# A decoder layer with an expert gather: seven places in the ring of gathered rows in place of eight

**Profile.** One profiled execution on the slowest core, in us unless ns is written; L12 is line 12 of the kernel. 1 busy time (PEld: TensorE's weight loads), 2 busy tenths in 40 slices (PEclk: granted clock), 3 DMA queues, 4 the chain that ended last, 5 costly groups with the idle time before them and its releaser, 6 DMA issues.

```text
span 3098.8 us, 53627 instructions
## 1 busy us (share of the span) xinstructions
PE 2349.9 (76%) x21008; PEld 942.9 (30%) x21008; DVE 2211.9 (71%) x5406; ACT 973.3 (31%) x2519; POOL 1312.7 (42%) x1143
## 2 busy tenths in 40 slices
PE   8999998688778887668877767587678676668656
PEld 4643333234333333224432122132222121222112
DVE  1586777678877878666677666687878777877775
ACT  1432332334534535113322222132323232223222
POOL 1134444334434344356555544343444444444442
PEclk9999999789899898878878888688898887888777
DMA  7699999999999999999999999999999999999997
GB/s 279 252 420 421 419 412 417 418 417 388 416 417 407 419 391 401 411 418 417 416 418 406 417 413 414 419 400 420 418 415 404 420 414 421 407 420 410 420 418 312
DMA packets 199140, 1250.66 MB, mean 404 GB/s; under 512 B 23872, under 2 KB 27480, under 8 KB 58336
## 3 DMA queue, kind: packets, MB, share of 16 engines
q0 software_dynamic: 159808, 1133.76, 89.0%
q1 hardware_dynamic: 37644, 113.19, 9.4%
q10 hardware_dynamic: 1436, 0.29, 0.0%
HBM read 1218.68 MB, written 28.65 MB: 403 GB/s over the span
## 4 chain that ended last, share of the span: by engine, by line
DMA 30%; PE 15%; DVE 7%; POOL 3%; issue 3%; DVEq 2%; ACT 2%; another core or an unknown queue 0%; POOLq 0%; ACTq 0%
DMA ring<-in_uv,idx 30%; PE sc L1101 7%; DVE ring L2042 4%; POOL ring L2289 3%; PE sc L1134 2%; PE route L1076 2%; PE sc L1103 1%; ACT diag L1528 1%; DVEq L2052 1%; POOL front L2305 1%; PE sc L955 0%; ACT hgelu L1523 0%; PE work L1122 0%; DVE front L2142 0%; PE sc L769 0%
## 5 line engine op out<-in xcount | busy, mean ns | idle before, releaser
L2289 POOL DMA_INDIRECT ring<-in_uv,idx x1056 | 1234.7, 1169 | 1616.2 <-PE sc L1103 1411.8
L2042 DVE CUSTOM_DVE_ANT_0 ring<-ring,xn_cur 128x1024 f32<-128x1024 f32 x1056 | 1281.9, 1223 | 642.4 <-DMA ring<-in_uv,idx 614.2
L1101 PE MATMUL sc<-ring,diag 32*32 32x512 f32 x8192 | 1242.0, 722 | 621.9 <-ACT diag L1528 561.8
L1103 PE MATMUL sc<-ring,diag 32*32 32x512 f32 x8192 | 1245.5, 722 | 0.2 <-issue 0.2
L1101 PEld LDWEIGHTS sc<-ring,diag 32*32 32x32 f32 x8192 | 275.6, 118 | 1398.4 <-ACT diag L1528 940.0
L1523 ACT ACTIVATE hgelu<-hdot 128x2 f32<-128x2 f32 x528 | 107.5, 204 | 1813.1 <-DVE hdot L2042 1749.0
L1528 ACT ACTIVATE diag<-gate_d,hgelu 128x32 f32<-128x32 f32 x1056 | 281.8, 314 | 21.2
L1103 PEld LDWEIGHTS sc<-ring,diag 32*32 32x32 f32 x8192 | 277.2, 118 | 9.2 <-issue 7.5
L629 PE MATMUL sc<-big,front 128*128 128x512 f32 x384 | 176.8, 603 | 0.7 <-issue 0.7
L1523 ACT ACT_TABLE_LOAD x129 | 165.5, 1283 | 2.3
L1076 PE MATMUL route<-big,xnT 128*128 128x256 f32 x592 | 141.6, 393 | 0.7 <-issue 0.7
(11 more groups left out here) (341 smaller groups left out, 2345.7 us busy)
## 6 DMA issues: line engine op xcount, KB each, us to landing
front<-wqk_scratch SPq DMA_DIRECT2D x18, 1024.0 KB
ring<-in_uv,idx POOLq DMA_INDIRECT x1056
big<-in_w_in SPq DMA_DIRECT2D x8, 1024.0 KB, 16.3
wqk_scratch<-front SPq DMA_DIRECT2D x8, 1024.0 KB, 7.0
big<-wqk_scratch SPq DMA_DIRECT2D x8, 1024.0 KB, 19.6
ring<-in_wq_t POOLq DMA_DIRECT2D x10, 512.0 KB, 13.7
x_a<-x_scratch SPq DMA_DIRECT2D x9, 512.0 KB
front<-in_x SPq DMA_DIRECT2D x8, 512.0 KB
```

The lines of the kernel that those rows point to most:

```text
L1101: pe.matmul(sc[own, 0, :], diag[own, r, :], uv_rows[own, place, D:D + W4], start=opens_sum, stop=closes).then_inc(row_added[r], 1)
L1103: pe.matmul(sc[other, 1, :], diag[own, r, :], uv_rows[own, place, D + W4:2 * D], start=opens_sum, stop=closes).then_inc(row_added[r], 1)
L2042: dve.tensor_tensor_reduce(uv_rows[:, row_of(k), 0:D], uv_rows[:, row_of(k), 0:D], xn_cur[:, :], 1.0, 0.0, ALU.mult, ALU.add, hdot[:, n % ...
L2289: pool.indirect_dma_start(uv_rows[:, row_of(k), :], None, uv, bass.IndirectOffsetOnAxis(ap=idx[:, n % PH, j:j + 1], axis=0)).then_inc(row_ ...
```

**Old kernel.**

| | us |
|---|---|
| median of three timed executions | 3102.7 |
| span of the profiled execution | 3098.8 |
| TensorE matmul busy | 2349.9 (76%) |
| VectorE busy | 2211.9 (71%) |
| GpSimd busy | 1312.7 (42%) |
| ScalarE busy | 973.3 (31%) |
| gathers of expert rows | 1,056 (first issue 137.8, last 3065.1) |
| granted TensorE clock, mean | 0.864 |

**Reference program.**

```python
def _peer_block(xb, wq, sub_keys, u_tab, v_tab):
    T = xb.shape[0]
    q = (xb @ wq).reshape(T, PEER_HEADS, 2, PEER_HALF)
    s = jnp.einsum('thpd,hpkd->thpk', q, sub_keys).astype(jnp.float32)
    s1, i1 = lax.top_k(s[:, :, 0], PEER_TOPK)
    s2, i2 = lax.top_k(s[:, :, 1], PEER_TOPK)
    cand = (s1[..., :, None] + s2[..., None, :]).reshape(T, PEER_HEADS, PEER_TOPK * PEER_TOPK)
    cidx = (i1[..., :, None] * PEER_KEYS + i2[..., None, :]).reshape(T, PEER_HEADS, PEER_TOPK * PEER_TOPK)
    top, sel = lax.top_k(cand, PEER_TOPK)
    idx = jnp.take_along_axis(cidx, sel, axis=-1)
    gate = jax.nn.softmax(top, axis=-1)
    u = u_tab[idx]
    h = jax.nn.gelu(jnp.einsum('td,thkd->thk', xb, u).astype(jnp.float32), approximate=False)
    v = v_tab[idx]
    return jnp.einsum('thk,thkd->td', (gate * h).astype(xb.dtype), v)
```

**Change tried.** The ring has seven places. The memory of eight places stays laid out, and the eighth (place 4) is not used; the wait of the eighth gather for the stores of the early projections, which read that memory, is gone. `ROWS` maps gathers to places in turn; the counts of the semaphores `row_added` are worked out for a number of gathers that seven does not divide.

```diff
--- before.py
+++ after.py
@@ -31,7 +31,7 @@
 LAM_INIT = 0.2
 SCALE = QK ** -0.5
 FMAX = -3.0e38
-RING = 8
+RING, PLACES = 7, 8
 QUADS = 4
 PAIRS = TOPK // 2
 SUMS = 2 * QUADS
@@ -270,8 +270,8 @@
         big_a, ring_a, fr = big[:, :], ring[:, :], front[:, :]
 
 
-        uv_rows = cut(ring_a, 0, RING, 2 * D)
-        ROWS = (5, 6, 7, 2, 3, 0, 1, 4)
+        uv_rows = cut(ring_a, 0, PLACES, 2 * D)
+        ROWS = (5, 6, 7, 2, 3, 0, 1)
 
         def row_of(k):
 
@@ -553,8 +553,11 @@
 
         def added(k):
 
-            prompt = min(k, N0 * TOPK) // RING
-            return SUMS * prompt + QUADS * (k // RING - prompt)
+            return sum(SUMS if u < N0 * TOPK else QUADS for u in range(k % RING, k, RING))
+
+        def added_by(r, k):
+
+            return added(k + (r - k) % RING)
 
         def stored(o, t):
 
@@ -2101,7 +2104,7 @@
                 if t > KEPT:
                     dve.wait_ge(x2_in, 16 * X2_LOADS[t])
                 for r in range(RING):
-                    dve.wait_ge(row_added[r], added((t + 1) * PH * TOPK))
+                    dve.wait_ge(row_added[r], added_by(r, (t + 1) * PH * TOPK))
                 dve.tensor_tensor(x2[:, 0:W4], x2[:, 0:W4], sc[:, 0, :], ALU.add).then_inc(x2_ready, 1)
                 for m in range(QUADS):
                     own, other = slice(m * NS, (m + 1) * NS), slice((m ^ 1) * NS, ((m ^ 1) + 1) * NS)
@@ -2155,7 +2158,7 @@
                 for q in range(QUADS):
                     dve.tensor_copy(g_fin_s[group[q], :], g_fin[group[q], quarter[q]])
                 for r in range(RING):
-                    dve.wait_ge(row_added[r], added(NN * TOPK))
+                    dve.wait_ge(row_added[r], added_by(r, NN * TOPK))
                 dve.tensor_tensor(x2_s, x2_s, sc[:, 0, 0:D // QUADS], ALU.add).then_inc(x2_ready, 1)
                 dve.drain()
                 dve.tensor_tensor_reduce(junk_s, x2_s, x2_s, 1.0, 0.0, ALU.mult, ALU.add, gst[:, NS2:NS2 + 1]
@@ -2281,9 +2284,6 @@
                     pool.wait_ge(ready[S0], filled(S0, ("out", EARLY - 1, 0)))
                 if k == ROWS.index(0):
                     pool.wait_ge(ready[S1], filled(S1, ("out", EARLY - 1, 1)))
-                if k == RING - 1:
-                    for o in range(1, 4):
-                        pool.wait_ge(qkuv_out[o], 16 * stored(o, EARLY - 1))
                 if k >= RING:
                     pool.wait_ge(row_added[k % RING], added(k))
                 pool.indirect_dma_start(uv_rows[:, row_of(k), :], None, uv,
```

**Effect.** The kernel now needs 0.91% more time.

With seven places the kernel took 3131.56 us (median of 4 executions, 3128.79 to 3132.59), against 3103.62 us for eight places on the same chip: a ratio of 1.0091, 95% interval [1.0079, 1.0104], or 27.9 us more. The profiled execution took 3128.79 us and spans 3126.7 us; the mean granted clock of TensorE is 0.863 (0.864 before), so the clock is no part of this.

A forecast was written before the change was run, and what follows sets the result against it. The prediction took the DMA engines to bound the kernel from about 160 to 3065 us. Nine dips of 2.5 us gave 22 us, less where weight loads fill in: 3102.7 + 18 = 3121 us, range 3105 to 3155 us.

The forecast's parts named there:

- What bounds the kernel: From about 160 to 3065 us the DMA engines bound the kernel, at about 417 GB/s.
- The mechanism, one gather less to live on while the consumers stall: In long consumer stalls the DMA queue, one gather shorter, runs dry 2.5 us earlier; over the run 22 us.
- The size of one dip, one gather or 2.5 us: At each dip of the DMA share, the engines run dry earlier by one gather's transfer, 2.5 us.
- A full DMA share as a sign that nothing can be lost: Outside the dips the DMA engines stay full with seven places, so the change is worth nothing there.
- about nine dips: Places over the whole run where the DMA share falls in consumer stalls; 9 x 2.5 = 22 us.
- the 22 us: Over the whole run, the loss from dips before any deduction for weight loads: 9 x 2.5 = 22 us.
- weight loads would fill in: In the dips, weight loads use some of the idle DMA time, so the loss is less than 22 us.
- the steady part: The stretches where the DMA engines stay full; there the change is worth nothing.
- A gather lands at the median 14.8 us: Gathers land 14.8 us after issue, mostly queueing; with seven places this should fall to about 12 us.
- In a long stall GpSimd waited up to 13.2 us: Longest GpSimd wait, 13.2 us, read as a consumer stall in which the DMA queue runs dry.
- The store wait of the eighth gather brings nothing: At the eighth gather, dropping this wait gains nothing, since the engines are full from 150 us on.
- The way to the other side, loads that land sooner with fewer gathers ahead of them, so that the stalls go: Weight and activation loads land sooner, so consumers' stalls and dips go: about 3093 us; chance of faster by over 0.2%: 0.07.

**Why the time rose by 28 us and was forecast to rise by 18.**

The forecast was 3121 us, with 3105 to 3155 us as its range; it came out at 3131.56 us.

**What bounds the kernel: right.** It said that the DMA engines do, at about 417 GB/s. Between 1200 and 2000 us they moved 415 GB/s with eight places and 413 with seven, and from the 385th to the 641st gather the delay grew by 2.5 us only.

**The mechanism, one gather less to live on while the consumers stall: right, and the main cause.** A kernel that keeps eight places in memory, and only lets no more than seven be in use, took 3130.55 us, against 3131.56 us for seven places and 3103.6 us for eight. So it is the number of gathers that may be under way, not the ring of odd length, not the place left out, not the smaller set of diagonals. With six in use (and a wait more in each gather) it took 3272.9 us, so an even number is no help. With seven in use only in 23 of the 66 rounds of 16 gathers, those around the points where the queue had nearly emptied before, it took 3121.6 us: about two thirds of the loss from a third of the gathers. At 700 us in the trace, where no place came free for some 10 us in both kernels, the delay of the dots grew from 3.1 us to 5.9 us in one stall.

**The size of one dip, one gather or 2.5 us: about right.** In the trace of the kernel with seven places the dots fell back by 2.8 us at 700 us, by 3.3 us at 920, by 3.6 us at 1100 and by 2.7 us at 2360. These are single executions: in the trace of the kernel with seven of eight places in use the same four read 2.5, 3.6, 2.1 and nothing. By the Trainium skill (page "DMA: Bandwidth & Descriptors", section "Anatomy of one DMA — SWDGE (gpsimd) path") a transfer takes about 2.0 us plus its bytes over 436 GB/s, which would be 4.4 us for one gather alone, an estimate from that page; the trace has 5.9 us as the shortest time from an issue to its dot with seven places, in which the issue itself and any wait for VectorE are contained, so it only bounds the transfer from above.

**A full DMA share as a sign that nothing can be lost: the step that failed.** The forecast multiplied 2.5 us by about nine dips that the DMA share of the kernel before showed, took 4 of the 22 us off because weight loads would fill in, and put the steady part, where the engines "stay full", at nothing. That part is not nothing. Up to 676 us the kernel before has no stretch of 20 us with a share under 0.99, and there the dots of the kernel with seven places went from 2.4 us early to 3.1 us late, 5.5 us of the 28. From 160 to 680 us the share was 1.01 in both, but the rate 414 and not 418 GB/s. The 23 rounds around a queue nearly dry gave 18.0 us when they alone had seven in use, and by difference some 9 us came from all the others; in the trace of the kernel with seven places the two parts are 21.3 and 6.9 us. That the sum of 18 us agrees with the 18.0 us of those rounds is partly luck: the 21.3 us of the trace are nearer to the 22 us before the deduction, and no run shows loads filling in. Stretches of 20 us with a share under 0.97 rose from 5 to 8, and gathers with less than 8 us from issue to dot from 6 to 35. A better sign before the change would have been the 62 gathers that had 8 to 10 us, beside the 6 under 8 us, as with one gather less in the queue that time shrinks by about 2.5 us; but 52 of the 62 lie in the 23 rounds, so they too say little of the others. What lowers the rate while the share stays full is open.

**"A gather lands at the median 14.8 us": a row misread.** The landing times 5.2/14.8/20.3 us are not those of the 1,056 gathers. The view of the ring from 200 to 3000 us, where only gathers go into it, has no such row, and the page gives no landing time for them, only for the weight loads that use the same memory earlier (13.7 us for those of `wq_t`). Cut to the first 160 us, the view of the ring before gives the same 5.2/14.8/20.3 us. With seven places the row read 3.5/13.2/20.1, but in the kernel of eight places with seven in use, which was as slow, it still read 14.8:

```profile
DMA to landing us min/median/max: 5.7/14.8/20.3
```

The right measure came out near it by luck: from issue to dot, the gathers that VectorE waited for had a median of 14.8 us before and 11.4 us after, a fall of 3.4 where 2.8 was forecast.

**"In a long stall GpSimd waited up to 13.2 us": also misread.** That longest wait is the first filling of the ring, when the ninth gather waits for the first place (13.25 us before its issue at 165.11 us), and no stall. The stall at 700 us had 9.2 us.

**The store wait of the eighth gather brings nothing: right.** Before the change that gather was issued at 150.92 us, 0.30 us behind the one ahead of it, as if there were no wait.

**The way to the other side, loads that land sooner with fewer gathers ahead of them, so that the stalls go: it didn't come.** The page's part on transfers (engine, count, KB each, median us to landing), before and after:

```profile
big<-wqk_scratch SPq DMA_DIRECT2D x8, 1024.0 KB, 19.6
```

```profile
big<-wqk_scratch SPq DMA_DIRECT2D x8, 1024.0 KB, 14.3
```

It looks as if these loads landed 5.3 us sooner for the smaller depth. But with seven of eight places in use, in a kernel as slow, the same row reads 20.2 us:

```profile
big<-wqk_scratch SPq DMA_DIRECT2D x8, 1024.0 KB, 20.2
```

Before the change four of the eight landed at a median of 14.4 us and four at 24.8, so their common median can jump between two groups. That a smaller depth lets them land sooner isn't shown. Nor was the stall at 700 us one of loads: TensorE, which frees the places, was held by a product that waited for ScalarE.

**What to carry to other kernels.**

In a kernel bound by its transfers a gather less in the queue cost almost nothing in the calm middle (415 and 413 GB/s) and most of its price around the consumers' stalls. So before a buffer is taken away, don't rely on the gaps of the DMA engines, as a full share hid some 5 us here. Take the time from each transfer's issue to its use, and count those whose time is less than one transfer (2.5 us here) above the shortest times: they are the ones for which the queue has nothing to spare. (That this count would have given the 28 us is argued, not shown.) And when a depth is tried out by waits, replace the wait and don't add one: here the added one cost 16.5 us, more than half of what was to be measured.

**What the runs showed of the hardware that was not expected.**

A second wait ahead of each gather on GpSimd costs time even where the first is implied by it: 3147.1 us with both and 3130.55 us with the later one alone, 16.5 us over 1,056 gathers (18 us, if each is taken against the kernel before on its own chip). How a wait that is already satisfied comes to cost this is open; what it would cost with eight gathers under way wasn't tried.

The first dot comes sooner with fewer gathers queued, and not because its gather lands sooner. The first issue and the eighth, before:

```profile
137.80 1.01 POOL L2289 DMA_INDIRECT ring<-in_uv,idx  x1 [9.03 <-DVE idx L2025]
...
150.92 0.94 POOL L2289 DMA_INDIRECT ring<-in_uv,idx  x1 [0.30 <-issue]
```

A copy of ScalarE, and VectorE up to the first dot, before:

```profile
153.41 1.08 ACT L1264 ACTIVATE front<-sc 128x512 f32<-128x512 f32 x2 [2.31 <-remote]
```

```profile
157.38 0.16 DVE L2051 RECIPROCAL gst<-es 128x1 f32<-128x1 f32 x1 [8.50 <-PE sc L1163]
...
158.50 1.28 DVE L2092 SCALAR_TENSOR_TENSOR xn_cur<-x_a,gst,g_ffn 128x1024 f32<-128x1024 f32 x1
159.91 1.23 DVE L2042 CUSTOM_DVE_ANT_0 ring<-ring,xn_cur 128x1024 f32<-128x1024 f32 x1
```

and the same after, where the eighth gather is issued at 162.25 us only:

```profile
137.87 1.01 POOL L2289 DMA_INDIRECT ring<-in_uv,idx  x1 [9.02 <-DVE idx L2028]
...
162.25 1.81 POOL L2289 DMA_INDIRECT ring<-in_uv,idx  x1 [11.56 <-PE sc L1106]
```

```profile
152.22 1.08 ACT L1267 ACTIVATE front<-sc 128x512 f32<-128x512 f32 x2 [0.93 <-PE sc L1166]
```

```profile
155.02 0.16 DVE L2054 RECIPROCAL gst<-es 128x1 f32<-128x1 f32 x1 [6.06 <-PE sc L1166]
...
156.14 1.28 DVE L2095 SCALAR_TENSOR_TENSOR xn_cur<-x_a,gst,g_ffn 128x1024 f32<-128x1024 f32 x1
157.55 1.23 DVE L2045 CUSTOM_DVE_ANT_0 ring<-ring,xn_cur 128x1024 f32<-128x1024 f32 x1
```

In both kernels the first dot starts 0.13 us behind the operation that makes its token (`xn_cur`), so it isn't the gather that it had to wait for. What came sooner is the chain ahead of it: VectorE waited for products of TensorE, these for copies of ScalarE, and before the change one of the copies waited 2.31 us for something that the profile calls remote; by the code it is the store out of the memory that this copy overwrites. All three kernels that could have eight gathers under way at this point had that wait of 2.31 us, and their first dot came 20.9 to 22.1 us behind the first issue. The four with seven didn't have it, and came to 19.7 us; with six it was 19.0 us. This reads as if the eighth gather held up the store; no run isolates it. The head start of 2.4 us (mean of the first eight dots) is nearly gone by the 65th gather, whose dot and the next seven come 0.2 us earlier on average, and it is no part of the 28 us.
